# Regrouped gates in the query projection of a two-block transformer

### Which function is being tuned?

```python
def forget_terms(z, lb):
    f = lb + (1.0 - lb) * jax.nn.sigmoid(z)
    logf = jnp.log(jnp.maximum(f, F_FLOOR))          # F_FLOOR = 1e-20
    key = (1.0 - lb) * jax.nn.sigmoid(-z)
    return logf, key

def token_mixer(h, w_in_l, w_out_l, conv_w_l, lbf, lbb, s0f, s0b, conv_fn):
    iv, zf, zb, q, g, cg, bg, hv = jnp.split(h @ w_in_l, SPLITS, axis=-1)
    o_rec, s_f, s_b = hgrn2_mix(q, iv, zf, zb, g, lbf, lbb, s0f, s0b)
    ...

# in hgrn2_mix, forwards and backwards in time:
    logf_f, k_f = forget_terms(zf, lbf)
    o_f, s_f = gla_chunk(q, k_f, iv, logf_f, s0f)    # begins with a running sum of logf
```

### What was edited?

The weight chunks of the projection come in another order: the eight of the logits first, then the four of the values, then the rest. The side programs are placed anew: the gates run in two lots of four (the forward and the backward direction), the transposes of the values follow behind. The bounds of a gate (times upper, plus lower) and the key's factor move from VectorE to ScalarE as an Identity activation and a multiplication. The clamp ahead of the two logarithms becomes one pass (the factor 2^60 goes into the logarithm's scale), the buffer `low` is no longer the values but eight chunks of `proj` that are filled later, and the running sum is written where it is needed, without a copy. For the backward direction the two halves of the running sum are placed one unit apart. ScalarE changes its function table twice more in each layer.

```diff
--- before.py
+++ after.py
@@ -174,7 +174,7 @@
     for l in range(DEPTH):
         chunks(a.w_mod[l], range(48))
     for l in range(DEPTH):
-        chunks(a.w_in[l], range(32))
+        chunks(a.w_in[l], (*range(4, 12), *range(4), *range(12, 32)))
         chunks(a.w_out[l], range(8))
         chunks(a.peer_wq[l], range(16))
     for i in range(4):
@@ -698,17 +698,17 @@
 
 
 
-    signals = "turned side_took sig keyed fed logs order summed"
-
-    def __init__(self, k, l, values, z, sums, gate):
-        self.k, self.l, self.values, self.z, self.sums, self.gate = k, l, values, z, sums, gate
-        self.low = values
+
+    signals = "turned side_took sig gated fed logs order summed"
+
+    def __init__(self, k, l, values, z, sums, low, gate):
+        self.k, self.l, self.values, self.z, self.sums, self.low, self.gate = k, l, values, z, sums, low, gate
 
     def pe(self, pe, s):
         k = self.k
         for c in range(HG_HEADS):
-            yield c + 2
-            pe.wait_ge(s.took, c + 1)
+            yield c + 10
+            pe.wait_ge(s.took, c + 9)
             if c >= 2:
                 pe.wait_ge(s.side_took, c - 1)
             for i in range(4):
@@ -716,66 +716,92 @@
             last.then_inc(s.turned, 1)
 
     def act(self, act, s):
-        k, z, sums = self.k, self.z, self.sums
-        for c in range(HG_HEADS):
-            yield c + 3
+        k, l, z, sums, low = self.k, self.l, self.z, self.sums, self.low
+
+        def gates(n):
+            upper, lower = k.upper[:, l, n:n + 1], k.lower[:, l, n:n + 1]
+            act.wait_ge(s.took, n + 1)
+            act.activation(sums[:, n, :], z[:, n, :], ACT.Sigmoid)
+            act.activation(z[:, n, :], z[:, n, :], ACT.Sigmoid, scale=-1.0).then_inc(s.sig, 1)
+            act.wait_ge(s.sig, n + 1)
+            act.activation(sums[:, n, :], sums[:, n, :], ACT.Identity, scale=upper, bias=lower).then_inc(s.gated, 1)
+            act.mul(z[:, n, :], z[:, n, :], upper)
+
+        def logs(n):
+            act.wait_ge(s.fed, n + 1)
+            act.activation(low[:, n, :], low[:, n, :], ACT.Ln, scale=2.0 ** 60)
+            act.activation(sums[:, n, :], sums[:, n, :], ACT.Ln).then_inc(s.logs, 1)
+
+        def turned(c):
             act.wait_ge(s.turned, c + 1)
             act.copy(k.v[:, :, c * P:(c + 1) * P], k.bank[SIDE_BANKS[c % 2]][:, :].rearrange("p (i d) -> p i d", i=4)).then_inc(s.side_took, 1)
-        for n in range(2 * HG_HEADS):
-            yield n + 6
-            act.wait_ge(s.took, n + 5)
-            act.activation(sums[:, n, :], z[:, n, :], ACT.Sigmoid).then_inc(s.sig, 1)
-            act.activation(z[:, n, :], z[:, n, :], ACT.Sigmoid, scale=-1.0).then_inc(s.keyed, 1)
-        load_tables(act)
-        for n in range(2 * HG_HEADS):
-            yield n + 15
-            act.wait_ge(s.fed, n + 1)
-            act.activation(self.low[:, n % 4, :], self.low[:, n % 4, :], ACT.Ln)
-            act.activation(sums[:, n, :], sums[:, n, :], ACT.Ln).then_inc(s.logs, 1)
+
+        for n in range(4):
+            yield n + 2
+            gates(n)
+        for n in range(4):
+            yield 7 + n // 2
+            if n == 0:
+                load_tables(act)
+            logs(n)
+        for n in range(4, 6):
+            yield n + 5
+            gates(n)
         for c in range(HG_HEADS):
-            yield c + 25
+            yield c + 11
+            if c < 2:
+                gates(c + 6)
+            turned(c)
+        for n in range(4, 8):
+            yield n + 10
+            if n == 4:
+                load_tables(act)
+            logs(n)
+        for c in range(HG_HEADS):
+            yield c + 21
             act.wait_ge(s.took, c + 17)
             act.activation(self.gate(c), self.gate(c), ACT.Silu)
 
     def dve(self, dve, s):
-        k, l, z, sums, low = self.k, self.l, self.z, self.sums, self.low
+        k, sums, low = self.k, self.sums, self.low
         order = Order(dve, s.order)
+        one = k.ones[:, 0:1].broadcast_to([P, SEQ])
+        first, second = slice(0, SEQ), slice(SEQ, TWO)
 
         def feed(n):
-            dve.wait_ge(s.sig, n + 1)
-            order(dve.tensor_scalar(sums[:, n, :], sums[:, n, :], k.upper[:, l, n:n + 1], k.lower[:, l, n:n + 1], ALU.mult, ALU.add))
-            order(dve.tensor_scalar(low[:, n % 4, :], sums[:, n, :], 1e-20, 2.0 ** 60, ALU.max, ALU.mult))
-            dve.tensor_scalar(low[:, n % 4, :], low[:, n % 4, :], 1.0, None, ALU.min)
+            dve.wait_ge(s.gated, n + 1)
+            dve.tensor_scalar(low[:, n, :], sums[:, n, :], 1e-20, 2.0 ** -60, ALU.max, ALU.min)
             dve.tensor_scalar(sums[:, n, :], sums[:, n, :], 2.0 ** -60, None, ALU.max).then_inc(s.fed, 1)
-            dve.wait_ge(s.keyed, n + 1)
-            dve.tensor_scalar(z[:, n, :], z[:, n, :], k.upper[:, l, n:n + 1], None, ALU.mult)
-
-        def run(n):
-            one = k.ones[:, 0:1].broadcast_to([P, SEQ])
+
+        def scan(n, cols):
+            return dve.tensor_tensor_scan(sums[:, n, cols], one, low[:, n, cols], 0.0, ALU.mult, ALU.add)
+
+        def begin(n):
             dve.wait_ge(s.logs, n + 1)
-            order(dve.tensor_tensor(sums[:, n, :], sums[:, n, :], low[:, n % 4, :], ALU.add))
-            for t0 in (0, SEQ):
-                cols = slice(t0, t0 + SEQ)
-                last = dve.tensor_tensor_scan(low[:, n % 4, cols], one, sums[:, n, cols], 0.0, ALU.mult, ALU.add)
-            order(last)
-            if n < HG_HEADS:
-                last = dve.tensor_copy(sums[:, n, :], low[:, n % 4, :])
-            else:
-                dve.tensor_copy(k.back_total[:, n - HG_HEADS:n - HG_HEADS + 1], low[:, n % 4, TWO - 1:TWO])
-                last = dve.tensor_tensor(sums[:, n, :], sums[:, n, :], low[:, n % 4, :], ALU.subtract)
-            last.then_inc(s.summed, 1)
-            dve.wait_ge(s.summed, n + 1)
-
+            order(dve.tensor_tensor(low[:, n, :], sums[:, n, :], low[:, n, :], ALU.add))
+            return scan(n, first)
+
+        def end(n):
+            last = scan(n, second)
+            if n >= HG_HEADS:
+                order(last)
+                order(dve.tensor_copy(k.back_total[:, n - HG_HEADS:n - HG_HEADS + 1], sums[:, n, TWO - 1:TWO]))
+                order(dve.tensor_tensor(sums[:, n, :], low[:, n, :], sums[:, n, :], ALU.subtract))
+
+        for n in range(4):
+            yield n + 4
+            feed(n)
         for n in range(4):
             yield n + 9
-            feed(n)
-        for n in range(4):
-            yield n + 17
-            run(n)
+            begin(n)
+            end(n)
+            yield n + 11
             feed(n + 4)
         for n in range(4, 8):
-            yield n + 18
-            run(n)
+            yield 2 * n + 7
+            begin(n)
+            yield 2 * n + 8
+            end(n)
 
 
 def hgrn_attention(k, q, key, bc, att):
@@ -1048,10 +1074,11 @@
 
             def evict(dve, c, bank, s):
                 t0, n = outs[c][2:]
-                return dve.tensor_copy(values[:, c, :] if c < 4 else proj[:, c - 4, t0:t0 + n], bank[:, 0:n])
+                at = c if c < 8 else c - 4
+                return dve.tensor_copy(values[:, c - 8, :] if c in range(8, 12) else proj[:, at, t0:t0 + n], bank[:, 0:n])
 
             gate = lambda c: proj[:, 12 + c, outs[16 + c][2]:TWO]
-            side = HgrnSide(k, l, values, proj[:, 0:8, :], H, gate)
+            side = HgrnSide(k, l, values, proj[:, 0:8, :], H, proj[:, 20:28, :], gate)
             stream(k, "w_in", outs, H[:, :, :], evict, norm=norm, ahead=False, tables=True, signals=side.signals,
                    pe_side=side.pe, act_side=side.act, dve_side=side.dve)
         for n, s0 in enumerate((0, SEQ)):
```

### What did one profiled run look like?

How to read it: one execution, slowest core, us unless ns; L and a number is a source line. 1 busy time by engine, 2 the same in 40 slices (tenths; PEclk the granted TensorE clock), 3 DMA queues, 4 the chain that set the end, 5 groups by cost and what they waited for, 6 DMA issues and landing times. The chain is left out here.

```text
span 4817.1 us, 55649 instructions
## 1 busy us (share of the span) xinstructions
PE 3915.7 (81%) x19691; PEld 2800.5 (58%) x19691; DVE 3020.0 (63%) x6086; ACT 1903.7 (40%) x4163; POOL 1048.7 (22%) x950
## 2 busy tenths in 40 slices
PE   7794697777777777685877777789989998899999
PEld 3584563223232222384632322689979987898899
DVE  7567556676676666567666765556566573565564
ACT  7532323333333333342433333445434353444553
POOL 0006214444444444104144443000010003000000
PEclk9896799999999999996899999999989997899999
DMA  9420139999999999530699999325524540254244
GB/s 381 150 88 0 53 143 421 421 417 418 414 414 414 417 415 412 241 117 18 233 421 421 419 416 413 106 68 170 163 79 154 163 149 1 79 167 148 72 160 139
DMA packets 205622, 1143.57 MB, mean 237 GB/s; under 512 B 23952, under 2 KB 25488, under 8 KB 106528
## 3 DMA queue, kind: packets, MB, share of 16 engines
q0 software_dynamic: 110592, 805.36, 40.5%
q1 hardware_dynamic: 94752, 334.65, 21.2%
HBM read 1138.87 MB, written 1.05 MB: 237 GB/s over the span
## 5 line engine op out<-in xcount | busy, mean ns | idle before, releaser
L1298 PE MATMUL bank<-rows,diag 128*128 128x512 f32 x2304 | 1086.3, 617 | 366.6 <-ACT diag L1357 356.6
L398 PE MATMUL bank<-x_high,w_high 128*128 128x272 f32 (+3 forms) x3560 | 1115.6, 313 | 97.2 <-DVE x_low L481 59.8
L398 PE MATMUL bank<-x_high,w_low 128*128 128x272 f32 (+3 forms) x3560 | 1095.5, 308 | 0.0
L398 PE MATMUL bank<-x_low,w_high 128*128 128x272 f32 (+3 forms) x3560 | 1093.9, 307 | 0.0
L1298 PEld LDWEIGHTS bank<-rows,diag 128*128 128x128 f32 x2304 | 425.2, 194 | 1020.4 <-ACT diag L1357 568.5
L1404 DVE CUSTOM_DVE_ANT_0 junk<-rows,hT 128x1024 f32<-128x1024 f32 x576 | 705.5, 1225 | 411.4 <-DMA rows<-in_peer_uv,expert 402.2
L423 ACT CAST w_high<-ring 128x1024 fp32r<-128x1024 f32 (+2 forms) x541 | 555.6, 1029 | 892.7 <-PE bank L398 879.7
L466 DVE TENSOR_TENSOR w_low<-ring,w_high 128x1024 fp32r<-128x1024 f32 (+2 forms) x541 | 647.7, 1199 | 373.2 <-ACT w_high L423 371.9
L1254 POOL DMA_INDIRECT rows<-in_peer_uv,expert x576 | 619.9, 1076 | 1093.3 <-PE bank L1298 789.0
L398 PEld LDWEIGHTS bank<-x_high,w_high 128*128 128x128 f32 (+1 forms) x3560 | 680.1, 191 | 150.6 <-issue 76.2
L398 PEld LDWEIGHTS bank<-x_low,w_high 128*128 128x128 f32 (+1 forms) x3560 | 681.9, 192 | 22.8
(11 more groups left out here) (396 smaller groups left out, 4560.6 us busy)
## 6 DMA issues: line engine op xcount, KB each, us to landing
ring<-in_w_gate_up SPq DMA_DIRECT2D x176, 512.0 KB, 3.4
ring<-in_w_mod SPq DMA_DIRECT2D x96, 512.0 KB, 5.3
ring<-in_w_in SPq DMA_DIRECT2D x64, 512.0 KB, 3.4
ring<-in_fox_w_in SPq DMA_DIRECT2D x64, 512.0 KB, 3.4
ring<-in_w_down SPq DMA_DIRECT2D x64, 512.0 KB, 3.5
ring<-in_peer_wq SPq DMA_DIRECT2D x32, 512.0 KB, 3.3
ring<-in_gdn_w_in SPq DMA_DIRECT2D x32, 512.0 KB, 4.3
ring<-in_w_down SPq DMA_DIRECT2D x32, 384.0 KB, 3.5
```

What stands on the lines that cost most here:

```text
L398: last = pe.matmul(k.bank[c % outs_banks][0:m, 0:nt], w[:, slot, cols], xx[:, t, t0:t0 + nt], start=(t == 0 and n_pass == 0), stop=(t == K ...
L1298: last = pe.matmul(k.bank[2 * (i % 2) + half][:, :], diag[:, n % 4, :], slot(n)[:, D + half * 512:D + (half + 1) * 512], start=(e == 0), s ...
```

### What were the times without the change?

| what | before |
|---|---|
| median of three runs | 4823.83 us |
| the profiled execution, its time | 4818.93 us |
| its span in the trace | 4817.1 us |
| TensorE matmuls busy | 3915.7 us, 81% |
| VectorE busy | 3020.0 us, 63% |
| ScalarE busy | 1903.7 us, 40% |
| mean granted clock of TensorE | 0.938 |
| VectorE, low half of a weight unit (L466) | 1.22 us |
| VectorE, one feed: its five passes of 128x512 (L746 to L751) | 0.54, 0.43, 0.43, 0.42, 0.48 us |
| VectorE, one run: add, two scans, copy (L756 to L762) | 0.68, 1.27, 0.43 us |
| ScalarE, high half of a weight unit (L423) | 1.05 us |
| ScalarE, sigmoid or logarithm of 128x512 | 0.61 to 0.63 us |
| ScalarE, load of a function table | 1.28 us |

### Did it help?

New time over old: 0.9972, so close to no change.

| | before | after |
|---|---|---|
| median, first set of runs (12 each) | 4820.01 us (4808.72 to 4828.02) | 4810.39 us (4800.82 to 4822.72) |
| ratio, first set | | 0.9972, 95% interval 0.9960 to 0.9984 |
| median, second set (17 and 6 runs) | 4824.04 us (4810.55 to 4831.74) | 4807.29 us (4798.39 to 4814.36) |
| ratio, second set | | 0.9964, 95% interval 0.9951 to 0.9977 |
| span of the profiled execution | 4817.1 us | 4801.2 us |

The account below looks back on a forecast made before the run. In the query projection TensorE was taken to set the pace when fed, with waiting casts and VectorE's gate passes costing time. 4823.8 - 12.4 (stalls) - 11 (narrow units) = 4800 us; predicted 4801 us, between 4794 and 4811.

Parts of the forecast that it names:

- The stall of the casts: Query projection, both layers: ScalarE's queue stands 15.65 us at a copy of turned values; ending it gives 6.2 us per layer.
- The narrow units: Layer 1's last 20 units, 256 columns each: 14.8 us lost to VectorE's gate passes, of which 11 us come back.
- ScalarE's added passes: Query projection: 16 passes of about 0.63 us and two table loads, 12.6 us per layer, of which 3 to 4 us cost time.
- the 28 passes taken off VectorE: Query projection, each layer: three of five passes in each feed and four copies leave VectorE, about 12 us.
- the way in which I had said that the change could lose: Query projection, both layers: ScalarE holds the casts back, its 12.6 us on the path, about 4828 us; no separate chance given.
- the two places of the gain: Query projection: the stalls of the casts in both layers, 12.4 us, and layer 1's narrow units, 11 us.
- a gain of over 0.2%: Whole kernel: faster by over 0.2%, chance 0.90; within 0.2% had 0.08, slower 0.02.

### Why was the prediction right, and where it was not?

**What came about, and why.** The kernel got faster because the weight casts and splits of the query projection (the high halves on ScalarE, the low halves on VectorE) no longer wait behind the gate work. The main cause is in layer 1, where from chunk 12 on the units are narrow (256 columns, 2.87 us of TensorE each) and VectorE's gate passes made them up to 6.1 us long: from the first eviction to the last the projection took 137.5 us in one trace of the kernel before and 136.0 in another, and 118.6 in two of the changed kernel. From unit 3 on that is TensorE's pace to about 0.1 us: eight units of 5.44, twenty of 2.87 and 1.9 us of transposes make 102.8, and it took 102.9. In steps: with the copies of the turned values placed later, alone, it took 133.3 us; with the gates placed in two lots (and the clamp and the copy of the sums saved) 123.0; with the bounds on ScalarE as well 118.6. So the new placement, together with the saved clamp and copy, brought 10.3 us of it, and the two passes moved from VectorE to ScalarE 4.4. How much of the 10.3 us the saved passes are was not measured; by their durations it is 4.3 at most, an estimate.

**The stall of the casts.** I said that ScalarE's queue stands 15.65 us at a copy whose transpose comes late, and that ending this gives 6.2 us in each layer. The mechanism was right: with the copies later, alone, layer 0 fell to 169.9 us, the level of the whole change. The size was wrong, and this is the term of the sum that failed: 12.4 us for both layers, where the runs show 5.4 to 8.6. I had compared the stretch with matmuls alone (49.60 us for eight units against 43.4), but the four transposes lie in it too and stay: they make four units 5.91 us long instead of 5.44, 1.9 us in all. Besides, in the trace that I read, TensorE's granted clock had fallen to 0.67 and 0.91 in the 8 us behind the stall, after 2.53 us in which it stood idle; in a second execution it stood idle as long, the clock was 1.00, and the projection 1.6 us shorter. A stall was worth 4.3 us in the one and 2.7 in the other.

**The narrow units.** I counted 11 of 14.8 us back and left 3 to 4 for ScalarE's added passes. All of it came back: 133.3 to 118.6 is 14.7 us. (I put the 28 passes taken off VectorE at about 12 us a layer; by the durations in the trace, 0.54, 0.43 and 0.48 us in eight feeds and 0.43 in four copies, they make 13.3. The 11 us weren't worked out from them.) ScalarE's new passes took longer than the 0.63 us that I had given them (0.82 for the bounds, 0.71 for the key), and yet nothing of that shows in the end, for most of them stand in wide units, where ScalarE mostly goes on to wait 1.9 us for TensorE before its next cast. Nor did ScalarE hold the casts back, the way in which I had said that the change could lose: with the two passes back on VectorE layer 1 became longer, 123.0 us, and not shorter. The Trainium skill (ScalarE: Activation LUTs, What ACT_TABLE_LOAD costs) says that each operand of one value per partition adds about 93 ns to an activation. The trace agrees: two of them made 0.82 of 0.63 us, one 0.71.

**What I did not see.** A stage behind the projection gave something back. In the output stage of layer 0, four short VectorE passes and GpSimd's convolution begin together; the stage took 28.4 us in the kernel before and 32.1 in the changed one (28.3 and 31.8 in a second execution of each). VectorE entered the stage 0.81 us after its last pass where it had been 0.54, and its head start on GpSimd fell from 0.32 to 0.02 us: its four passes took 7.79 us for 4.93, and the shortest of them 1.41 us where it had been 0.35. With GpSimd held until they were done they took 1.14 us, and the stage 25.5. Alone one pass takes 0.35 us; beside GpSimd the median was 2.05, about the length of one GpSimd pass (1.89 to 2.34 us). The Trainium skill (SBUF — State Buffer, SBUF: two separate sides) says that a GpSimd operation and a VectorE operation in a mode with two ports share a pair of ports under an exclusive lock, which whichever starts first holds for its whole instruction. The durations here agree with that; the mode of these passes no run here shows. Why VectorE's sequencer came to this stage 0.27 us later in the changed kernel isn't shown. It did so in both traces of that kernel and in the one with GpSimd held; with the bounds put back on VectorE, a few instructions of difference, it entered after 0.54 us again and the four passes took 4.93 us. That kernel has most of the faster gates and not the loss, so the loss doesn't follow from faster gates as such; what in the program sets the entry stays open.

**The sum.** By the second trace of before, the projections gained 2.7 and 17.4 us, 20.1 together; less 3.6 in the output stage this makes 16.5 us. By the first trace it is 4.3 and 18.9 less 3.6, 19.6 us. The timed runs say 13.5 us (7.7 to 19.3) in one set and 17.4 (11.1 to 23.6) in another. I had forecast 23. So the direction, the time within its range and the two places of the gain held, and the size of the gain was too large: the stall was over-counted by 3.8 to 7 us and the loss in the output stage was missed, while the narrow units gave 3.7 us more than I had said. That the time came out inside the range was in part luck. At 4810.4 us it lies 0.6 us within the end at 4811, and single runs of the changed kernel spread from 4800.8 to 4822.7. I had also started from 4823.8 us, the median of three runs, where twelve runs of the kernel before gave 4820.0: the start was 3.8 us too high, and so the forecast stood nearer to what was measured than the gain was. Nor does the first set alone show a gain of over 0.2%: its interval is 0.16 to 0.40%, that of the second 0.23 to 0.49%.

**What stays open.** The modulation stage ahead of all this, which the change doesn't touch, lasted 137.3 and 139.3 us in the two traces of the kernel before (first cast to the stage behind it), and 140.8 to 143.8 us in the six traces of kernels with the change or a part of it. Over its middle 100 us the mean granted clock was 0.98 and 0.97 in the former and 0.93 to 0.98 in the latter, which overlap. The DMA engines were busy throughout (a share of 0.97 to 1.00 in all eight) and moved 390 and 379 GB/s in the former, 366 to 378 in the latter, so the stage was longer where its weights came in more slowly. Why they did isn't shown: chance and a side effect of the changed program aren't told apart. By the mean of two traces each the stage took 4.1 us more in the changed kernel, which would leave 12.4 to 15.5 us of the sum above.

### What carries over to other kernels?

A queue that prepares operands for TensorE should hold no wait for something that TensorE does later than the unit being prepared: place the consumer one unit behind the producer in program order, and count where each engine's side program really begins. Put side work of VectorE and ScalarE where TensorE's units are long; here the placement, with a clamp and a copy saved, brought 10.3 us, the passes moved between engines 4.4. When passes of VectorE and GpSimd begin a stage together, put the short ones that others wait for ahead by a wait, since here a few tenths of a microsecond in their starts decided over 3.6 us.

### What was unexpected in the hardware?

The duration of VectorE's passes beside GpSimd went with how far VectorE started ahead: 4.93, 6.64 and 7.79 us for the same four passes with GpSimd 0.32, 0.17 and 0.02 us behind, 1.14 us without it. And the same idle time of TensorE, 2.53 us, was followed by a granted clock of 0.67 in one execution and 1.00 in the next, 1.6 us of difference in a stretch of five units.
